# Scores of sliding-window attention: from one zero-padded product over 128 rows to two products over 64 rows each

**Profiler page.** One profiled execution on the slowest core, in us unless ns is written; L12 is line 12 of the kernel. 1 busy time (PEld: TensorE's weight loads), 2 busy tenths in 40 slices (PEclk: granted clock), 3 DMA queues, 4 the chain that ended last, 5 costly groups with the idle time before them and its releaser, 6 DMA issues.

```text
span 499.7 us, 8359 instructions; the slowest of 8 cores (498.5 to 499.7 us)
## 1 busy us (share of the span) xinstructions
PE 487.7 (98%) x2528; PEld 413.3 (83%) x2528; DVE 384.7 (77%) x496; ACT 329.3 (66%) x469; POOL 39.9 (8%) x72
## 2 busy tenths in 40 slices
PE   7999999999999999999999999999999999999994
PEld 6778888888888888988999888889788878888883
DVE  4779675876978587658988987986934979999794
ACT  5585444447535444579787888768864889888682
POOL 1003210111010000101121001200000100000001
PEclk9999999999999999999999999999999999999998
DMA  7997996745865766549977698999999999998961
GB/s 228 327 340 224 295 320 230 247 129 179 223 177 190 206 194 210 162 133 296 297 225 238 216 277 242 267 330 331 290 328 339 338 321 322 288 282 249 326 202 43
DMA packets 34875, 125.67 MB, mean 252 GB/s; under 512 B 4176, under 2 KB 4304, under 8 KB 34448
## 3 DMA queue, kind: packets, MB, share of 16 engines
q1 hardware_dynamic: 31632, 114.57, 72.3%
q0 software_dynamic: 2912, 10.23, 7.7%
q10 hardware_dynamic: 288, 0.34, 0.2%
HBM read 124.53 MB, written 0.59 MB: 250 GB/s over the span
## 4 chain that ended last, share of the span: by engine, by line
PE 88%; DMA 4%; DVE 2%; issue 2%; SPq 2%; ACT 1%; DVEq 0%; ACTq 0%
PE bank L452 25%; PE bank L454 25%; PE bank L453 24%; PE bank L494 4%; DMA raw<-in_weights 4%; PE bank L495 2%; PE bank L519 1%; PE bank L676 1%; DVE wsp L1112 1%; PE bank L556 1%; SPq L357 1%; SPq L348 1%; PE bank L780 1%; PE bank L662 1%; PE bank L574 1%
## 5 line engine op out<-in xcount | busy, mean ns | idle before, releaser
L834 ACT ACTIVATE wsp<-raw 128x1024 fp32r<-128x1024 f32 x204 | 212.3, 1059 | 96.2 <-PE bank L454 78.1
L1112 DVE TENSOR_TENSOR wsp<-raw,wsp 128x1024 fp32r<-128x1024 f32 x204 | 241.4, 1226 | 14.4 <-ACT wsp L834 13.3
L452 PE MATMUL bank<-wsp,hT 128*128 128x512 f32 x376 | 149.2, 397 | 2.6 <-DVE wsp L1163 1.4
L454 PE MATMUL bank<-wsp,hT 128*128 128x512 f32 x376 | 146.8, 390 | 0.0
L453 PE MATMUL bank<-wsp,hT 128*128 128x512 f32 x376 | 146.5, 390 | 0.0
L452 PEld LDWEIGHTS bank<-wsp,hT 128*128 128x128 f32 x376 | 70.6, 188 | 20.6 <-issue 6.9
L454 PEld LDWEIGHTS bank<-wsp,hT 128*128 128x128 f32 x376 | 70.6, 188 | 15.1
L453 PEld LDWEIGHTS bank<-wsp,hT 128*128 128x128 f32 x376 | 70.7, 188 | 13.6
L452 PE MATMUL bank<-wsp,actT 128*128 128x512 f32 x132 | 53.0, 402 | 0.0
L454 PE MATMUL bank<-wsp,actT 128*128 128x512 f32 x132 | 51.6, 391 | 0.0
L453 PE MATMUL bank<-wsp,actT 128*128 128x512 f32 x132 | 51.5, 390 | 0.0
(11 more groups left out here) (193 smaller groups left out, 579.0 us busy)
## 6 DMA issues: line engine op xcount, KB each, us to landing
raw<-in_weights SPq DMA_DIRECT2D x204, 512.0 KB, 6.9
begin<-in_weights SPq DMA_DIRECT2D x8, 384.0 KB, 7.9
ahead<-in_weights SPq DMA_DIRECT2D x3, 1024.0 KB, 11.8
rep<-rel_dram POOLq DMA_DIRECT2D x32, 64.0 KB, 5.4
xs<-in_x SPq DMA_DIRECT2D x1, 1024.0 KB, 18.8
begin<-in_mem POOLq DMA_DIRECT2D x1, 1024.0 KB, 10.8
begin<-in_memT POOLq DMA_DIRECT2D x1, 1024.0 KB, 16.4
ahead_bias<-in_weights POOLq DMA_DIRECT2D x1, 1024.0 KB, 11.5
```

The costliest lines, as they stand in the source:

```text
L452: pe.matmul(o, lhs[0], rhs[0], start=start, stop=False)
L454: return pe.matmul(o, lhs[1], rhs[0], start=False, stop=stop)
L834: e.activation(wsp[:, n % SPLIT, 0, :], come(n), ACT.Copy).then_inc(high_made, 1)
L1112: e.tensor_tensor(wsp[:, n % SPLIT, 1, :], come(n), wsp[:, n % SPLIT, 0, :].bitcast(F32), ALU.subtract).then_inc(low_made, 1)
```

**Old kernel.**

| | before |
|---|---|
| median of 3 runs | 501.26 us (501.12 to 501.39) |
| profiled execution | 501.26 us, slowest core 499.7 us from first to last instruction |
| spans of the cores | 498.5 to 499.7 us |
| granted TensorE clock, mean | 0.996 to 0.999 of full speed |
| PE busy in the span | 487.7 us, 98% |
| PEld, DVE, ACT busy | 413.3, 384.7, 329.3 us |
| HBM read | 124.53 MB, 250 GB/s over the span |

**Task.**

```python
q, k, v, c_pre, b_post, u, g_attn, g_conv = split_cols(h @ w_in[l], IN_WIDTHS)
# 16 query heads of 64, 4 key heads of 64; each 128-query block sees its own and the previous key block
logits = jnp.einsum('bnqhgd,bnkhd->bnhgqk', qb, kb).astype(jnp.float32) * (HEAD_DIM ** -0.5)
logits = jnp.where(visible[:, :, None, None], logits + bias, NEG_INF)
probs = jax.nn.softmax(jnp.concatenate([logits, sink], axis=-1), axis=-1)[..., :-1]
out = jnp.einsum('bnhgqk,bnkhd->bnqhgd', probs.astype(vb.dtype), vb)
```

**Change tried.** The head g of a pair uses only its own 64 rows of the array. `kz` loses the factor two and the zeros: rows 0 to 63 hold the keys of g = 0, rows 64 to 127 those of g = 1, and a matmul for g takes rows `own = slice(g * HD, (g + 1) * HD)` of `qT` and of `kz`, 256 columns, and writes to bank g. Two pairs of heads are done in one call: bank g holds head g of both. So a call has 12 matmuls (two pairs, three products, two halves) where two calls had 6, and there are 4 calls, in slots 1, 4, 7 and 10. The halves alternate: bank 0, bank 1, bank 0, and so on.

The DVE follows: one `score(m)` for two pairs, with two sums and then two maxima of the same sizes as before, both sums ahead of both maxima; `exponents(j)` waits for all four. POOL's clearing goes, and ACT and DVE each make the key parts in one instruction of 128 rows in place of two of 64.

```diff
-             ("kz", [P, 2, 2, 2, KEYS], F32R), ("vv", [P, 2, KVH * HD], F32), ("cv", [P, DT, P], F32),
+             ("kz", [P, 2, 2, KEYS], F32R), ("vv", [P, 2, KVH * HD], F32), ("cv", [P, DT, P], F32),
...
-            pool.wait_ge(block_done, END[("down", 0, CHUNKS - 1)])
-            pool.memset(kz[:, :, :, :, :].bitcast(F32), 0.0).then_inc(kz_zero, 1)
...
-            def scores(j):
-
-                if j % 4 == 0:
-                    pe.wait_ge(qT_low, j // 4 + 1)
-                if j == 0:
-                    pe.wait_ge(kz_low, 2)
-                if j < 2:
+            def scores(m):
+
+                if m % 2 == 0:
+                    pe.wait_ge(qT_low, m // 2 + 1)
+                if m == 0:
+                    pe.wait_ge(kz_low, 1)
                     pe.wait_ge(v_made, 2)
                 else:
-                    pe.wait_ge(scored, j - 1)
-                three(bank[j % 2][:, :], both(qT, j, slice(0, P)),
-                      [kz[:, part, j // 4, :, :].rearrange("p g k -> p (g k)") for part in range(2)],
-                      True, True).then_inc(qk_done, 1)
+                    pe.wait_ge(scored, 2 * m)
+                for j in (2 * m, 2 * m + 1):
+                    for q_part, k_part in ((0, 0), (0, 1), (1, 0)):
+                        for g in range(2):
+                            own = slice(g * HD, (g + 1) * HD)
+                            ins = pe.matmul(bank[g][:, j % 2 * KEYS:(j % 2 + 1) * KEYS], qT[own, q_part, j, :],
+                                            kz[own, k_part, j // 4, :], start=(q_part, k_part) == (0, 0),
+                                            stop=q_part == 1)
+                ins.then_inc(qk_done, 1)
...
-                if i in SCORE_SLOT:
-                    scores(SCORE_SLOT.index(i))
+                if i in SCORE_SLOT[::2]:
+                    scores(SCORE_SLOT[::2].index(i))
...
-            for g in range(2):
-                own = slice(g * HD, (g + 1) * HD)
-                e.activation(kz[own, 0, :, g, :], bank[4][own, :].rearrange("p (a k) -> p a k", a=2), ACT.Copy
-                             ).then_inc(kz_high, 1)
+            e.activation(kz[:, 0, :, :].rearrange("p a k -> p (a k)"), bank[4][:, :], ACT.Copy).then_inc(kz_high, 1)
...
-                e.wait_ge(maxed, j + 1)
+                e.wait_ge(maxed, 2 * (j // 2) + 2)
...
+            def score(m):
+
+                e.wait_ge(qk_done, m + 1)
+                for g in range(2):
+                    heads = slice(pair_head(2 * m, g), pair_head(2 * m, g) + 2)
+                    e.tensor_tensor(bias[:, heads, 0:KEYS], bank[g][:, :].rearrange("p (j k) -> p j k", j=2),
+                                    bias[:, heads, 0:KEYS], ALU.add).then_inc(scored, 1)
+                if m == 0:
                     e.wait_ge(sink_set, 1)
-                e.tensor_reduce(nmx[:, heads], bias[:, heads, :], AX.X, ALU.max, negate=True).then_inc(maxed, 1)
+                for g in range(2):
+                    heads = slice(pair_head(2 * m, g), pair_head(2 * m, g) + 2)
+                    e.wait_ge(scored, 2 * m + g + 1)
+                    e.tensor_reduce(nmx[:, heads], bias[:, heads, :], AX.X, ALU.max, negate=True).then_inc(maxed, 1)
```

More of the change, by code:

```diff
@@ L235, in build @@
         q_made, q_turned, qT_high, qT_low = sem("q_made"), sem("q_turned"), sem("qT_high"), sem("qT_low")
-        k_turned, kz_zero, kz_high, kz_low = sem("k_turned"), sem("kz_zero"), sem("kz_high"), sem("kz_low")
+        k_turned, kz_high, kz_low = sem("k_turned"), sem("kz_high"), sem("kz_low")
         qk_done, scored, maxed, exp_done = sem("qk_done"), sem("scored"), sem("maxed"), sem("exp_done")
@@ L949, in _ @@
             e.wait_ge(k_turned, 1)
-            e.wait_ge(kz_zero, 1)
-            for g in range(2):
-                own = slice(g * HD, (g + 1) * HD)
-                e.activation(kz[own, 0, :, g, :], bank[4][own, :].rearrange("p (a k) -> p a k", a=2), ACT.Copy
-                             ).then_inc(kz_high, 1)
+            e.activation(kz[:, 0, :, :].rearrange("p a k -> p (a k)"), bank[4][:, :], ACT.Copy).then_inc(kz_high, 1)
             q_evac(1)
@@ L1325, in _ @@
             keep(END[("q", 0)] + SPLIT - 2)
[L1326 to L1330, removed]
+            e.wait_ge(kz_high, 1)
+            minus(kz[:, 1, :, :].rearrange("p a k -> p (a k)"), bank[4][:, :],
+                  kz[:, 0, :, :].rearrange("p a k -> p (a k)")).then_inc(kz_low, 1)
             keep(END[("q", 1)] + SPLIT - 2)
@@ L1399, in _ @@
                     qT_low_of(1, bank[7], qT_high, 2).then_inc(qT_low, 1)
-                if i in SCORE_SLOT:
-                    score(SCORE_SLOT.index(i))
+                if i in SCORE_SLOT[::2]:
+                    score(SCORE_SLOT[::2].index(i))
                 if 1 <= i <= DT:
```

**After the run.** Change in run time: -0.29%.

The changed kernel's median is 499.8 us, against 501.2 for the kernel before. The measured ratio is 0.9971, with a 95% interval of 0.9958 to 0.9985. So it is faster by some 0.3% or 1.4 us, little more than what a measurement of this kernel can tell from no change. The forecast was 499.1, that is 2.2 us less than 501.26.

What follows compares the result with a forecast made beforehand. The prediction took PE's stream to bound the changed stage. From 501.26 us it took 2.4 for the score matmuls and added 0.2 for the DVE's burst, giving 499.1 us, range 498.0 to 502.7.

Steps and rivals of the forecast that it cites:

- PE bounds the stage, and a microsecond off its stream is gained: Stage from 237 to 306 us: PE busy all 69.00 us, so time taken out of its stream is gained unless DVE becomes late.
- The two halves work at once, a step costs 0.12: In each score call, matmuls on the two row halves overlap; six steps of 0.12 us make 0.72 us a call.
- A change of shape costs 0.06: At the two ends of each score call, PE was to pay 0.06 us per change of matmul shape.
- the sum's 2.4 us: PE's score matmuls: four calls at 3.36 us in all against 5.74 before, so 2.4 us less.
- third case: Rival in the score calls: halves at once, array emptied at each change, 0.16 us each; 4.2 us, total 499.7; chance 0.11.
- old scores: PE's score matmuls before the change: five pairs at 0.74 and three at 0.68, 5.74 us in all.
- The 0.2 us for the DVE's burst: Slots 1 to 3: two sums and two maxima in a row might make PE wait for bank 4's sum; 0.2 us added.
- ACT and POOL at nothing: ACT's saved key copy and later exponents, and POOL's dropped clearing of kz, were to change the time by 0.
- Its own sign: Mark of emptying at a call's end: 0.16 us or more extra between the last score and the next matmul.
- What comes behind the stage takes nothing back: Behind slot 11 work starts by the others' progress, so PE's gain was let through to the end in full.

**Why the prediction was half right.**

- **PE bounds the stage, and a microsecond off its stream is gained: right.** 1.38 us less in the stage, 1.4 us (0.28% to 0.29%) less in the total, both times that it was measured.
- **The two halves work at once, a step costs 0.12: right.** 0.117 measured, 24 steps 2.81 us for 2.88 forecast. Twelve on the same rows cost 0.118 each. The Trainium skill's "TensorE: Matmul & The Clock Gate", Part 3, had said that row groups overlap some 4 ns apart; 3 to 10 ns here.
- **A change of shape costs 0.06: the step that failed.** It costs 0.18 (twice as many calls) or 0.175 (single starts), so the eight cost 1.45 us and not 0.48: 0.97 more, which is why of the sum's 2.4 us only 1.38 came. I took 0.06 from the earlier trace rows, and there was no change of rows in them; the prediction said so against its third case and did not say it against its own term. The 0.06 wasn't even a change's price. What the first matmul of 512 columns takes longer behind a convolution block (244.71 to 244.99, 0.28 where 0.227 is usual), the first convolution matmul behind the scores takes less: 245.45 to 245.57, 0.12 where 0.17 is usual.

```profile
245.57 0.22 PE L495 MATMUL bank<-hT,wsp 128*128 128x130 f32 x1
```

  The 24 old matmuls at 0.227 are 5.45 us; after is 2.81 + 1.45 = 4.26, and with the 1.38 gained that makes 5.64 for before, so 0.19 is left for its 16 changes, 0.01 each. The 1.0 us that is missing from the 2.4 is thus 0.97 for the changes, 0.10 for old scores that cost 5.64 and not 5.74, less 0.07 for the cheaper steps.
- **The 0.2 us for the DVE's burst: not paid.** I had 0.2 us of room left and it was 0.94. From the first sum to the convolution taps the DVE takes 248.10 - 245.71 = 2.39 us, 0.92 more than before and not 1.4, because two sums in a row overlap and no maximum waits for its sum; the note on reading the rows, that DVE durations add up directly, holds only roughly. With a start that is 0.16 later in the stage the sum out of bank 4 comes 1.09 later (249.96 - 236.64 = 13.32 against 249.04 - 236.81 = 12.23), and PE comes to the block only 0.34 sooner (14.54 against 14.88), not 0.74, since the call in slot 1 is longer than the one before. 2.37 - 1.09 - 0.34 = 0.94. That the mechanism is real is shown by the calls of four pairs, where 0.36 us were paid. The unpaid 0.2 stood against the price of the changes and brought the forecast nearer to the result; that is luck.
- **ACT and POOL at nothing: right.** The first exponents end at 250.66 by the ACT's order of time (251.0 was said), PE turns from 253.05 (252.9); the sum out of bank 5 ended at 252.16 (252.5).

```profile
250.47 0.19 ACT L959 ACTIVATION_READ_ACCUMULATOR bias<-bias,nmx 128x1 f32 x1
```

- **The case that came nearest** is the third, at once with the array emptied at each change: 0.16 a change, 4.2 us for the calls (4.26 measured), 499.7 us. I gave it 0.11. Its own sign, 0.16 us or more between the last score and the next matmul, did not show: 0.097 there, as the price is spread over four places. By the Trainium skill's "TensorEngine Tiling (Array Packing)", Key Properties, a change of tiling mode drains the engine. The price fits that. The weight loads show a part of it. The first load behind the first call in the kernel before, and then the loads of the first call and the two behind it in the changed kernel:

```profile
245.23 0.19 PEld L494 LDWEIGHTS bank<-hT,wsp 128*128 128x128 f32 x1
```

```profile
244.63 0.77 PEld L652 LDWEIGHTS bank<-kz,qT 64*128 64x128 f32 x12
245.53 0.19 PEld L491 LDWEIGHTS bank<-hT,wsp 128*128 128x128 f32 x1
245.64 0.19 PEld L492 LDWEIGHTS bank<-hT,wsp 128*128 128x128 f32 x1
```

  Before, that load starts 0.225 us ahead of its own matmul (245.45), and inside a call of the changed kernel loads start 0.11 to 0.12 ahead of theirs. At all eight changes of the changed kernel, on all cores, the load starts 1 to 4 ns ahead of its matmul, as here at 244.63 and 245.53; the one at 245.64 is ahead again (245.76). So no weights are loaded ahead across a change of rows. That the price is paid per change is shown; how much of it the late load makes up, and whether the array also stands empty, is not settled, since the ends of matmuls are modelled.
- **What comes behind the stage takes nothing back: right.** From its end to the last instruction most cores take as long as before (207.7 to 208.6 us, before 207.7 to 208.1), and SP's waits are 119.5 us for the 122.6 of the earlier trace rows:

```profile
SPq L347 <- DVE wsp L1109: 119.5, 71, 10.0
```

**What to carry to other kernels.**

Two products that fill half the rows each can run side by side, and cost then what one of them costs. Count the changes between full and half rows before you count columns: here each costs as much as one and a half steps, so a call of three steps gains nothing over the padded product, six steps gain 0.35 us, and longer calls run into the engine that has to take the sums out. A price read where the change in question doesn't occur is no price, however near the row.

**What the runs showed of the hardware.**

- PE works ahead of the program's order across row halves: with runs of three on one half all starts came in twos, with runs of six the fourth start, one of the other half, was 7 ns behind the third. The Trainium skill's "TensorE: Matmul & The Clock Gate", Part 3, says that matmuls start strictly in program order; the run with six in a row does not agree.
- Both halves' weights load at once as well: in the changed kernel's first call the two loads of a step, recorded with 182 to 186 ns each, start 3 to 10 ns apart.
- Across a change between 128 and 64 rows the next weights are not loaded ahead: the load starts 1 to 4 ns before its matmul, inside a call 0.11 to 0.12 us before it. A change costs 0.18 us.
- A matmul of 256 columns with new weights costs 0.118 us on 64 rows alone, as on 128 rows (0.12): using half the rows saves nothing until another runs in the other half.
